# Query tiles projected last, the FFN's first gate and up units taken without the norm's root, and the final squares summed between the down units

### Which function is being tuned?

```python
def decoder_layer(x, pos, shift_prev, wkv_prev, pool_prev, conv_prev, mla_past, p):
    proj = rmsnorm(x, p['g_mix']) @ p['w_in']
    ya, shift_new, wkv_new = rwkv7_mix(proj[..., :A_COLS], shift_prev, wkv_prev, p)
    yb, ckv_new, kr_new = mla_mix(proj[..., A_COLS:A_COLS + B_COLS], pos, mla_past, p)
    yc, pool_new = pool_mix(proj[..., A_COLS + B_COLS:], pool_prev, pos, p)
    x = x + jnp.concatenate([ya, yb, yc], axis=-1) @ p['w_out']
    yf, conv_new = conv_ffn(rmsnorm(x, p['g_ffn']), conv_prev, p)
    return x + yf, (ckv_new, kr_new, wkv_new, shift_new, pool_new, conv_new)

def conv_ffn(xn, conv_prev, p):
    h = xn @ p['w_up']
    up, gate = h[..., :D_FF], h[..., D_FF:]
    gx = jnp.concatenate([conv_prev.astype(h.dtype), gate], axis=1)
    gc = p['conv_b'] + p['conv_w'][0] * gx[:, 0:T]
    for j in range(1, CONV_WIDTH):
        gc = gc + p['conv_w'][j] * gx[:, j:j + T]
    return (jax.nn.silu(gc) * up) @ p['w_down'], gx[:, T:]

def rmsnorm(x, g):
    return x * lax.rsqrt(jnp.mean(x * x, axis=-1, keepdims=True) + NORM_EPS) * g
```

### What does the change do?

Three places are changed. The tile list puts the narrow RWKV tiles ahead and the three "qn" query tiles last, so that the last tile is qn 2 instead of the RWKV gate tile; the query products now wait for it to be copied. In the recurrence, NQ of the block after next follows the product R of b's first chunk, and NQ of the block after that follows U of b's second chunk; before, both stood between the two chunks. In the last stage a copy of the residual with the norm's gain is kept, from which gate 0 and up 0 are computed without the root; the root's reciprocal is multiplied in after the products (VectorE, instead of ScalarE's copy for gate 0). The sum of squares for that norm stands ahead of up 0, behind gate 0. At the end, seven of the eight blocks of the final sum of squares stand ahead of the last half down unit, ScalarE writes the residual times the final gain, and VectorE applies the root in two operations of four blocks each, in place of eight.

```diff
@@ -86,8 +86,8 @@
 FULL += [("rwkv", m, m * P, P) for m in range(3, 9)]
-SELF = [("pool", m, B + m * P, P) for m in range(2)] + [("qn", m, A + m * P, P) for m in range(3)]
-SELF += [("qr", 0, QR, P), ("qr", 1, QR + P, HD)] + [("rwkv", m, m * P, P) for m in (0, 1, 2, 10)]
+SELF = [("pool", m, B + m * P, P) for m in range(2)] + [("rwkv", m, m * P, P) for m in (0, 1, 2, 10)]
+SELF += [("qr", 0, QR, P), ("qr", 1, QR + P, HD)] + [("qn", m, A + m * P, P) for m in range(3)]
@@ -741,6 +741,7 @@
                     w = KC if j < 2 else HD
+                    tile_copied(pe, tile_no("qn", 2))
                     for y in range(G3):
@@ -1179,7 +1180,9 @@
                 next_b = opening(b + 2)
-                all_ops += following[:1] + carried(b, 0) + following[1:] + next_b[1:] + carried(b, 1) + next_b[:1]
+                first, second = carried(b, 0), carried(b, 1)
+                all_ops += following[:1] + first[:1] + following[1:] + first[1:]
+                all_ops += second[:2] + next_b[1:] + second[2:] + next_b[:1]
@@ -2171,7 +2174,8 @@
         xsq = tiled(c8b.take("residual_squared", KD * NF), KD)
-        ybuf = tiled(c8b.take("y_out", KD * NY), KD)
+        gained_words = c8b.take("residual_gained", KD * NF)
+        x_gained, ybuf = tiled(gained_words, KD), tiled(gained_words[:, 0:KD * NY], KD)
         cv, th = ([c8b.take(f"{n}{i}", NY) for i in range(2)] for n in ("conv", "silu_tanh"))
@@ -2189,6 +2193,7 @@
             sem("final_recip"), sem("final_scaled"))
+        r_g, e_g = sem("residual_gained"), sem("final_gained")
@@ -2223,36 +2228,45 @@
                         taken_unit(pe, before[x])
-                    if x == ("gate", 0, 0):
+                    if x == ("up", 0, 0):
                         pe.wait_ge(r_sq, KD)
...
                         last.then_inc(r_sum, 1)
+                    if x == ("down", KD - 1, 1):
+                        pe.wait_ge(e_sq, KD - 1)
+                        for k in range(KD - 1):
+                            pe.matmul(PS[7][:, 0:NY], ones, xsq[:, k, 0:NY], start=(k == 0), stop=False,
+                                      skip_group_check=True)
                     if kind == "down" and m == 0:
...
                         if x == ("gate", 0, 0):
+                            pe.wait_ge(r_g, k + 1)
+                        elif x == ("gate", 1, 0):
                             pe.wait_ge(r_n, k + 1)
-                        v = {"out": lambda: mixT[:, k], "gate": lambda: xf[:, k], "up": lambda: xf[:, k, own_cols],
+                        z = xf if m else x_gained
+                        v = {"out": lambda: mixT[:, k], "gate": lambda: z[:, k], "up": lambda: z[:, k, own_cols],
                              "down": lambda: hh[:, HF * half + k]}[kind]()
...
                 pe.wait_ge(e_sq, KD)
-                for k in range(KD):
-                    last = pe.matmul(PS[7][:, 0:NY], ones, xsq[:, k, 0:NY], start=(k == 0), stop=(k == KD - 1))
-                last.then_inc(e_sum, 1)
+                pe.matmul(PS[7][:, 0:NY], ones, xsq[:, KD - 1, 0:NY], start=False, stop=True, skip_group_check=True
+                          ).then_inc(e_sum, 1)
...
                     if kind == "out":
+                        if m == 0:
+                            nc.scalar.activation(epsc[:, 2:3], epsc[:, 0:1], ACT.Sqrt)
                         act.wait_ge(r_cp, m + 1)
                         nc.scalar.activation(xsq[:, m], xres[:, m], ACT.Square).then_inc(r_sq, 1)
-                    elif kind == "gate":
+                    elif kind == "gate" and m:
                         act.wait_ge(u_mm, j + 1)
@@ -2264,8 +2278,12 @@
                     elif half:
+                        if m == KD - 2:
+                            nc.scalar.activation(epsc[:, 3:4], epsc[:, 0:1], ACT.Sqrt)
                         act.wait_ge(f_dn, m + 1)
                         nc.scalar.activation(xsq[:, m, 0:NY], xres[:, m, own_cols], ACT.Square).then_inc(e_sq, 1)
+                        nc.scalar.activation(ybuf[:, m], xres[:, m, own_cols], ACT.Copy, scale=vec("norm_final_g", m)
+                                             ).then_inc(e_g, 1)
                     if x == ("out", KD - 1, 0):
@@ -2307,6 +2325,8 @@
                                                   op1=ALU.mult))
+                    if f == 0:
+                        link(dve.tensor_tensor(cv[0], cv[0], rinv8[:, own_cols], ALU.mult))
                     dve.wait_ge(u_mm, j + 1)
@@ -2318,6 +2338,9 @@
                                           ).then_inc(r_cp, 1)
+                        dve.wait_ge(r_cp, m + 1)
+                        dve.tensor_scalar(x_gained[:, m], xres[:, m], vec("norm_ffn_g", m), None, ALU.mult
+                                          ).then_inc(r_g, 1)
                     elif kind == "gate" and m:
@@ -2332,15 +2355,17 @@
                         dve.wait_ge(r_ri, 1)
+                        dve.tensor_tensor(gbuf[0], PS[unit_bank["gate", 0, 0]][:, 0:NF], rinv8, ALU.mult
+                                          ).then_inc(f_g, 1)
                         for k in range(KD):
-                            dve.scalar_tensor_tensor(out=xf[:, k], in0=xres[:, k], scalar=vec("norm_ffn_g", k),
-                                                     in1=rinv8, op0=ALU.mult, op1=ALU.mult).then_inc(r_n, 1)
+                            dve.tensor_tensor(xf[:, k], x_gained[:, k], rinv8, ALU.mult).then_inc(r_n, 1)
                 dve.wait_ge(e_rt, 1)
...
                 dve.wait_ge(e_ri, 1)
-                for k in range(KD):
-                    dve.scalar_tensor_tensor(out=ybuf[:, k], in0=xres[:, k, own_cols], scalar=vec("norm_final_g", k),
-                                             in1=rinv8[:, 0:NY], op0=ALU.mult, op1=ALU.mult).then_inc(e_y, 1)
+                dve.wait_ge(e_g, KD)
+                for k in range(0, KD, 4):
+                    dve.tensor_tensor(ybuf[:, k:k + 4], ybuf[:, k:k + 4],
+                                      rinv8[:, 0:NY].unsqueeze(1).broadcast_to([P, 4, NY]), ALU.mult).then_inc(e_y, 4)
```

### Where does the old version spend its time?

One profiled execution on the slowest core, in us unless ns is written; L12 is line 12 of the kernel. 1 busy time (PEld: TensorE's weight loads), 2 busy tenths in 40 slices (PEclk: granted clock), 3 DMA queues, 4 the chain that ended last, 5 costly groups with the idle time before them and its releaser, 6 DMA issues. The chain is left out here.

```text
span 680.6 us, 15233 instructions; the slowest of 8 cores (668.3 to 680.6 us)
## 1 busy us (share of the span) xinstructions
PE 641.5 (94%) x6596; PEld 523.4 (77%) x6596; DVE 314.7 (46%) x738; ACT 169.1 (25%) x336; POOL 75.3 (11%) x160
## 2 busy tenths in 40 slices
PE   3999999999978999999999999999999799999995
PEld 3788787888955754685676569777779799999995
DVE  4736336555795566761333563434324154444102
ACT  6512222110142423340032113221224211111001
POOL 0100002100154344011100000000000011111000
PEclk9999999999997999995899999997999899999999
DMA  8711111110411122023220000000018798899400
GB/s 253 236 63 62 63 63 63 62 63 32 125 44 37 55 69 73 20 68 90 97 68 2 2 1 3 3 1 1 2 38 349 245 336 280 274 296 347 175 1 34
DMA packets 20688, 69.70 MB, mean 102 GB/s; under 512 B 3935, under 2 KB 4802, under 8 KB 20622
## 3 DMA queue, kind: packets, MB, share of 16 engines
q1 hardware_dynamic: 17934, 59.81, 26.0%
q0 software_dynamic: 2688, 8.92, 4.5%
HBM read 67.71 MB, written 1.01 MB: 101 GB/s over the span
## 5 line engine op out<-in xcount | busy, mean ns | idle before, releaser
L245 PE MATMUL bank<-normed_hi,w_in_hi 128*128 128x344 f32 x240 | 81.0, 337 | 10.6 <-DVE w_in_lo L1052 8.3
L2240 PE MATMUL bank<-ffn_in,ffn_w 128*128 128x140 f32 (+1 forms) x704 | 83.8, 282 | 1.9 <-DVE ffn_in L2336 1.9
L2240 PEld LDWEIGHTS bank<-ffn_in,ffn_w 128*128 128x128 f32 x704 | 83.6, 190 | 2.1 <-DVE ffn_in L2336 2.1
L246 PE MATMUL bank<-normed_hi,w_in_lo 128*128 128x344 f32 x240 | 78.2, 326 | 0.0
L247 PE MATMUL bank<-normed_lo,w_in_hi 128*128 128x344 f32 x240 | 78.2, 326 | 0.0
L245 PEld LDWEIGHTS bank<-normed_hi,w_in_hi 128*128 128x128 f32 x240 | 46.4, 193 | 20.5 <-issue 8.4
L246 PEld LDWEIGHTS bank<-normed_hi,w_in_lo 128*128 128x128 f32 x240 | 46.5, 194 | 0.0
L247 PEld LDWEIGHTS bank<-normed_lo,w_in_hi 128*128 128x128 f32 x240 | 46.5, 194 | 0.0
L2240 PE MATMUL bank<-inner,ffn_w 128*128 128x138 f32 x352 | 41.7, 280 | 0.0
L2240 PEld LDWEIGHTS bank<-inner,ffn_w 128*128 128x128 f32 x352 | 41.6, 190 | 0.0
L1716 PE MATMUL bank<-latentsT,queries_catT 128*128 128x512 f32 x72 | 38.4, 626 | 0.1
(11 more groups left out here) (330 smaller groups left out, 1065.1 us busy)
## 6 DMA issues: line engine op xcount, KB each, us to landing
ffn_w<-in_w_up SPq DMA_DIRECT2D x44, 512.0 KB, 5.4
ffn_w<-in_w_down SPq DMA_DIRECT2D x16, 704.0 KB, 8.8
w_in_raw<-in_w_in SPq DMA_DIRECT2D x21, 512.0 KB, 4.4
xT_raw<-in_xT SPq DMA_DIRECT2D x8, 516.0 KB, 10.7
ffn_w<-in_w_out SPq DMA_DIRECT2D x8, 512.0 KB, 8.6
constants<-in_c_const SPq DMA_DIRECT2D x1, 629.0 KB, 14.8
spread_heads<-in_c_spread SPq DMA_DIRECT2D x1, 576.0 KB, 4.8
residual<-in_x_own SPq DMA_DIRECT2D x1, 560.0 KB, 10.9
```

The costliest lines, as they stand in the source:

```text
L245: pe.matmul(out, w[0], x[0], start=first, stop=False)
L246: pe.matmul(out, w[1], x[0], start=False, stop=False)
L2240: last = pe.matmul(bank[:, 0:n], w[:, k], v, start=(k == 0 and half == 0), stop=(k == blocks_of(x) - 1 and (kind != "down" or half == 1)))
```

### How long did it take before?

| what | value |
|---|---|
| time, median of 3 runs | 682.88 us |
| profiled execution: its own time | 682.38 us |
| its span (core 6, the slowest) | 680.6 us |
| spans of cores 0 to 7 | 679.0, 676.3, 672.7, 679.4, 668.6, 668.3, 680.6, 668.7 us |
| granted TensorE clock, cores 0 to 7 | 0.973, 0.978, 0.983, 0.970, 0.986, 0.986, 0.966, 0.981 |
| busy, core 6: TensorE, VectorE, ScalarE, GpSimd | 641.5, 314.7, 169.1, 75.3 us |
| granted clock of core 6 in 200-210, 210-220 us | 0.68, 0.80 |
| granted clock of core 6 in 310-330 us | 0.50 |
| granted clock of core 6 in 460-470, 470-480 us | 0.82, 0.66 |
| idle time of TensorE at the barrier, until its first recurrence product at 205.94 us | 6.44 us |
| idle time of TensorE in 250-310, 330-400, 460-470 us | 4.84, 2.98, 1.39 us |

### What was predicted before the run?

TensorE bounds the kernel, busy 641.5 of 680.6 us, so only idle stretches and the tail can be won. 682.9 - 2.0 - 1.0 - 2.5 - 1.0 = 676.4 us, taken as 675.8 for the clock; range 669.5 to 680.5.

### Did it help?

The kernel now needs 1.0% less time.

The changed kernel takes 676.33 us (median of 4 runs, 675.28 to 677.63) against 683.00 us before (4 runs, 682.51 to 683.71): a ratio of 0.9899, 95% interval 0.9876 to 0.9922, so 6.7 us less. The forecast was 675.8 us.

The account below looks back on a forecast made before the run.

Parts of the forecast that it names:

- The FFN entrance: Between last out product and gate 0: gate 0 and up 0 cover 2.7 of 4.9 us; gain 2.5 us.
- The barrier behind the projection: End of input projection: 3 us less VectorE work, about 1 lost to query products' wait; gain 2.0 us.
- The recurrence: NQ between R and U gives TensorE work while VectorE takes R, shrinking mask waits; gain 1.0 us.
- The tail: Kernel's end: moving seven sum blocks wins nothing; eight output multiplications become two wide ones; gain 1.0 us.
- The clock: Granted clock: a shorter idle stretch may save another microsecond or two; forecast lowered from 676.4 to 675.8 us.
- The opposite danger: Reordered recurrence: one more 20 us half-clock stretch on some core costs up to 10 us, about 686; slower overall 0.05.

### Why the prediction held, and where its terms were off

The kernel is bound by TensorE, which is busy for 94% of the span before and after, so a gain had to come from its idle stretches or from what follows its last product. The measured 6.7 us do. The main cause is the FFN entrance: before, 4.9 us passed between the last product of the output units and the first of gate 0, in which TensorE worked only on a sum of squares of 2.16 us, and with gate 0 and up 0 taken from the residual without the root it goes straight on. With that part alone the stage from its first product to the last residual addition took 137.8 us instead of 140.8, 3.0 us less at the same time at the lower clock level, more than any other part. With all parts but the recurrence order together the kernel took 676.26 us, 0.9923 of before (0.9894 to 0.9951).

*The FFN entrance, forecast 2.5 us.* The step was that the sum of squares stays, behind gate 0, and that gate 0 and up 0 cover the rest of the gap but for 0.2 us. Measured 3.0. The mechanism was right: the sum stayed and took 1.92 us, the idle time ahead of gate 1 is 0.3 us. 4.90 less 1.92 less 0.3 are 2.7 of the 3.0; the other 0.3 were not broken down. VectorE's longer queue (eight gained copies, the root multiplied in twice) cost nothing: no unit behind gate 1 waits.

*The barrier behind the projection, forecast 2.0 us from VectorE's shorter last tiles.* With the tile list alone it took 20.5 us instead of 22.3 on five cores, 21.3 to 21.5 on three: 1.5 us on average. The mechanism was right, and where it acted fully it gave 1.9. The forecast took 3 us less work of VectorE and 1 us lost again, because the query products now wait for the last copied tile. The last two narrow tiles cost VectorE 0.30 us each instead of 1.35 and 1.57, which is 2.3 us less, and 0.4 us are lost again behind the first of them. The new dependency costs TensorE 0.5 us, but TensorE is ahead of VectorE there. What was missed is a second gap: on two cores of the changed kernel VectorE stood 0.9 and 1.6 us ahead of its rotary (rope) multiplications. The profile puts it down to the products that they read, though the first pair of those had long been done by its records; what held it stays open.

*The recurrence, forecast 1.0 us, because TensorE gets NQ as work while VectorE takes R.* The mechanism was right, and the term was sized too low. The order alone takes 1.9 us of idle time from TensorE (9.8 instead of 11.6 on average), and the changed kernel has 2.2 less than before: the waits of R for the masks (2.4 us on four cores, 3.2 to 3.5 on the others) and of U (0.4 to 0.7) are gone, those for the state rose from 0.6 to between 0.9 and 1.5, and a softmax piece now waits 1.0. That the mask of NQ would delay the state chain, the reason for forecasting little, came to under 1 us. The kernel's time does not resolve the effect: the order alone gave 0.9988 of before (0.9948 to 1.0028), and leaving the order out of the change gave 676.26 us instead of 676.33, by ratios to the kernel before 0.9923 instead of 0.9899. The length of the recurrence differs by up to 17 us between cores of one kernel, mostly with their time at the lower clock level. A straight line through the recurrences of all 64 profiled cores gives 0.51 us for each us at the lower level; with half of that time taken off, six kernels with the old order have 308.3 to 308.8 us and two with the new order 306.0 and 306.8: 2.1 us less.

*The tail, forecast 1.0 us, all from the output multiplications and none from the dealt sums.* Measured 0.74. The split was right, the size was not: the eight multiplications took 2.27 us at the end of the kernel, the two wide ones take 1.37, and 0.74 of these 0.9 us reach its end. With the sums dealt ahead of the last down unit, the last stage and its tail took 149.16 us; with all of them at the end 149.14; before, 149.89. TensorE has no gap ahead of its last unit, so 1.65 us of products put there are 1.65 us later at its end.

*The clock, forecast another 0.6 us, from a shorter idle stretch at the barrier.* Not seen as a gain: the mean granted clock of the eight cores was 0.978 before and 0.978 after. This step failed. The low stretch at the barrier did become shorter on most cores (6.8 us instead of 10.2 on seven of eight), but most of what went had lain in the idle time, where it costs nothing: behind the recurrence's first product 5.8 us were left instead of 6.7. In the rest of the recurrence the profiled executions had 15.8 us at the lower level instead of 12.8, around 310, 350 and 460 us. Whether the change has a part in that is open; with all parts but the order it was 13.3, with the order alone 10.3. The opposite danger, one more long stretch at half clock on some core that would bring 686 us, did not come: the slowest core after had 0.971, the slowest before 0.966.

Added by the measured terms: 1.6 (barrier) + 2.2 (idle time in the recurrence) + 3.0 + 0.74 is 7.5 us, against 6.7 in the time and 6.6 in the cores' mean. The difference is about the 1 us that the changed kernel's cores lost in the recurrence by 21.6 us at the lower level instead of 19.5. The forecast's sum of 7.1 came close partly by luck: terms that were too large (barrier, tail, clock) stood against two that were too small (entrance, recurrence).

### What carries over to other kernels?

A norm's root is a factor per row or column, so the first products behind it can start on the unscaled input and be scaled afterwards; the gain is the engine's idle time, and the sum of squares can follow the first product instead of standing ahead of it. Work dealt ahead of the last unit of an engine that is never idle there is only moved: ask for the gap before putting something into it. When single cores differ by more than the change is worth, cut the span at fixed points and compare the pieces, the idle time and the time at the lower clock level in them; here pieces outside the recurrence agreed to 0.1 us where the times were uncertain by 2, and the recurrence became comparable once half of its time at the lower level was taken off. A shorter idle stretch also shortens the low clock at it, but look how much of that lay behind the stretch, where there is work.

### What did the runs show of the hardware?

Most of the difference between cores is TensorE's clock. Over 284 spans of single cores of the kernel before with a mean granted clock above 0.96 (38 executions), a straight line gives 7.2 us of span for each 0.01 of mean clock. In the recurrences of all eight kernels one us at the lower level cost 0.51 us. The records know two levels only, 1.2 and 2.4 GHz. A fall comes in the barrier's idle stretch on every core, but also around 310 us, where core 6 of the kernel before had TensorE busy for 8.1 us of the 9 ahead of the fall and for all of the 20 us behind it. The page "TensorE: Matmul & The Clock Gate" of the Trainium skill says, in its section "What's actually happening", that the lower level is the default and that activity lifts it; the two levels and the fall behind the barrier agree with it.

The same page warns, in "Seeing it yourself", that dense products on three or more cores of a die bring the clock to 1.95 GHz. The traces of this case do not agree: no record has a level other than the two above. With all eight cores in the last stage the granted clock is 1.00 but for a low stretch of mostly 3.4 us, and on core 2 of the kernel with the FFN entrance alone 1024 fp32 products of 138 or 140 columns took 121.31 us at 1.00, 0.118 us each; the measurement decides.

A product inside a running stream costs its spacing, alone it costs its length: 14 records of the dealt sum took 1.65 us, the last 2 by themselves 0.52.
